# An expert bias product of 128 rows, and passes of one block that prepare one block only

## The diff under test

`bparts`, `pickf` and `pick` become 128 rows tall, with zeros below row 64, so that the bias product contracts over 128 rows. The semaphores of the x blocks are split in one set for A and one for B. A pass of one block gathers only block A (its gather counts for both) and counts B's semaphores up without the work. Block B of a pass of two blocks is no longer transposed at the end of the pass before but behind item 0 of block A in its own pass, and the first items go A0, transposes of B, A1, B0, B1.

```diff
-        bparts = sb("bparts", [2 * E, 2 * FF], R32)
-        pickf = sb("pickf", [2 * E, E])
+        bparts = sb("bparts", [P, 2 * FF], R32)
+        pickf = sb("pickf", [P, E])
...
-            link(v.tensor_copy(bparts[:], bgu[:]))
+            link(v.memset(pickf[:], 0.0))
+            link(v.memset(bparts[2 * E:P, :].bitcast(F32), 0.0))
+            link(v.tensor_copy(bparts[0:2 * E, :], bgu[:]))
...
-        pick = sb("pick", [2 * E, P], R32)
+        pick = sb("pick", [P, P], R32)
...
-            def gather():
+            def gather(nb):
-                for b in range(2):
+                for b in range(nb):
...
-                        .then_inc(ev("gathered"), 16)
+                        .then_inc(ev("gathered"), 16 if nb == 2 else 32)
...
+                if nb == 1:
+                    pe.sem_inc(ev("xB_trans"), 2)
                 for n in range(NI):
...
+                    if n == 1 and nb == 2:
+                        pe.wait_ge(ev("lo_made"), ps_ * NI + NRAW + 2)
+                        item(1, 0)
+                        item(0, 1)
+                        item(1, 1)
+                        continue
                     pe.wait_ge(ev("lo_made"), ps_ * NI + NRAW + n + 1)
+                    if n == 0 and nb == 2:
+                        item(0, 0)
+                        x_transposes(ps_, 1)
+                        continue
                     for b in range(nb):
                         item(n, b)
...
-                    if n >= 10:
-                        x_transposes(ps_ + 1, n - 10)
+                        x_transposes(ps_ + 1, 0)
...
# ScalarE
-                    split({"raw": 16 * (ps_ * (NI // NRAW) + m // NRAW + 1), "mm": ps_ * 24 + 2 * (m - NHL) + 4}, m)
+                    after_b = 1 if nb == 2 and m == NHL else 0
+                    split({"raw": 16 * (ps_ * (NI // NRAW) + m // NRAW + 1),
+                           "mm": ps_ * 24 + 2 * (m - NHL) + 4 + after_b}, m)
+                if nb == 1:
+                    act.sem_inc(ev("xB_hi"), 2)
                 for n in range(NI):
                     ahead(n)
+                    if n == 0 and nb == 2:
+                        x_split(ps_, 1)
...
-                        x_split(ps_ + 1, n - 10)
+                        if n == 10:
+                            x_split(ps_ + 1, 0)
...
# VectorE
+                if nb == 1:
+                    dve.sem_inc(ev("xB_lo"), 2)
                 for n in range(NI):
                     ahead(n)
+                    if n == 0 and nb == 2:
+                        x_rest(ps_, 1)
...
-                    if n >= 10:
-                        x_rest(ps_ + 1, n - 10)
+                    if n == 10:
+                        x_rest(ps_ + 1, 0)
```

More of the change, by code:

```diff
@@ L1487, in body @@
                 pool.wait_ge(ev("ids"), ps_ * 32 + 32)
-                pool.wait_ge(ev("x_trans"), ps_ * 4 + 4)
+                pool.wait_ge(ev("xA_trans"), ps_ * 2 + 2)
+                pool.wait_ge(ev("xB_trans"), ps_ * 2 + 2)
                 turn()
-                gather()
+                gather(nb)
                 pool.wait_ge(ev("y_made"), ps_ * 4 + 4)
@@ L1513, in _ @@
             total = over_passes(pool, "pool_pass", body)
-            pool.wait_ge(ev("x_trans"), total * 4 + 4)
+            pool.wait_ge(ev("xA_trans"), total * 2 + 2)
+            pool.wait_ge(ev("xB_trans"), total * 2 + 2)
             turn()
-            gather()
+            gather(1)
             pool.wait_ge(ev("y_made"), total * 4 + 4)
@@ L1534, in x_transposes @@
                     if b:
-                        pe.wait_ge(ev("x_lo"), ps_ * 4 + 1 + half)
+                        pe.wait_ge(ev("xA_lo"), ps_ * 2 + 1 + half)
                         turn()
@@ L1539, in x_transposes @@
                         last = t.transpose(t_bank(half)[:, k * P:(k + 1) * P], xg[b][:, kk * P:(kk + 1) * P], ident[:])
-                    last.then_inc(ev("x_trans"), 1)
+                    last.then_inc(ev("xB_trans" if b else "xA_trans"), 1)
             def body(e, nb, ps_, row0):
@@ L1550, in item @@
                         if n < 2:
-                            pe.wait_ge(ev("x_lo" if part == 2 else "x_hi"), ps_ * 4 + 2 * b + n + 1)
+                            pe.wait_ge(ev(f"x{'AB'[b]}_{'lo' if part == 2 else 'hi'}"), ps_ * 2 + n + 1)
                         elif n >= 8 and part != 1:
@@ L1571, in a_transposes @@
                         if p == 0:
-                            pe.wait_ge(ev("x_lo"), ps_ * 4 + 4)
+                            pe.wait_ge(ev("xA_lo"), ps_ * 2 + 2)
+                            pe.wait_ge(ev("xB_lo"), ps_ * 2 + 2)
                         before = p - (1 if nb == 2 else 2)
@@ L1596, in body @@
                         turn()
-                    if n >= 10:
-                        x_transposes(ps_ + 1, n - 10)
-            pe.sem_inc(ev("x_trans"), 4)
+                        x_transposes(ps_ + 1, 0)
+            pe.sem_inc(ev("xA_trans"), 2)
+            pe.sem_inc(ev("xB_trans"), 2)
             pe.sem_inc(ev("mm_done"), 2)
             pe.wait_ge(ev("gathered"), 32)
-            for b in range(2):
-                x_transposes(0, b)
+            x_transposes(0, 0)
             over_passes(pe, "pe_pass", body)
@@ L1621, in x_split @@
                 for half in range(2):
-                    act.wait_ge(ev("x_trans"), ps_ * 4 + 2 * b + half + 5)
+                    act.wait_ge(ev("xB_trans" if b else "xA_trans"), ps_ * 2 + half + 3)
                     a.copy(xhi[b][:, half * KH:(half + 1) * KH].rearrange("p k n -> p (k n)"), t_bank(half))\
-                        .then_inc(ev("x_hi"), 1)
+                        .then_inc(ev("xB_hi" if b else "xA_hi"), 1)
             def body(e, nb, ps_, row0):
@@ L1635, in body @@
                         for b in range(nb):
-                            act.wait_ge(ev("mm_done"), ps_ * 24 + 2 * n + b + 3)
+                            early = 1 if nb == 2 and n == 1 and b == 0 else 0
+                            act.wait_ge(ev("mm_done"), ps_ * 24 + 2 * n + b + 3 - early)
                             step(a.activation(sg[b][:, p % 2], mm_bank(p, b)[:, 0:PC:2], ACT.Sigmoid, scale=ALPHA),
@@ L1657, in _ @@
                 split({"raw": 16 * (n // NRAW + 1), "mm": None}, n)
-                if n in (1, 2):
-                    x_split(0, n - 1)
+                if n == 1:
+                    x_split(0, 0)
             over_passes(act, "act_pass", body)
@@ L1674, in x_rest @@
                 for half in range(2):
-                    dve.wait_ge(ev("x_hi"), ps_ * 4 + 2 * b + half + 1)
+                    dve.wait_ge(ev("xB_hi" if b else "xA_hi"), ps_ * 2 + half + 1)
                     hs = slice(half * KH, (half + 1) * KH)
@@ L1678, in x_rest @@
                                     xhi[b][:, hs].rearrange("p k n -> p (k n)").bitcast(F32), ALU.subtract)\
-                        .then_inc(ev("x_lo"), 1)
+                        .then_inc(ev("xB_lo" if b else "xA_lo"), 1)
             def body(e, nb, ps_, row0):
@@ L1684, in ahead @@
                     split(m, ps_ * NI + m + 1)
-                v.tensor_copy(pick[:], pickf[:, bass.ds(e, 1)].broadcast_to([2 * E, P])).then_inc(ev("picked"), 1)
+                v.tensor_copy(pick[:], pickf[:, bass.ds(e, 1)].broadcast_to([P, P])).then_inc(ev("picked"), 1)
                 def product(p, b):
@@ L1724, in _ @@
                 split(n, n + 1)
-                if n in (1, 2):
-                    x_rest(0, n - 1)
+                if n == 1:
+                    x_rest(0, 0)
             over_passes(dve, "dve_pass", body)
```

## The computation

```python
gu = xblk @ w_gu[e] + b_gu[e]                  # (128,1024) @ (1024,2048)
gate = jnp.minimum(gu[:, 0::2], 7.0)
up = jnp.clip(gu[:, 1::2], -7.0, 7.0)
act = (up + 1.0) * gate * jax.nn.sigmoid(1.702 * gate)
yb = act @ w_dn[e] + b_dn[e]                   # (128,1024) @ (1024,1024)
y = y.at[row_tok].add(yb * row_w[:, None])     # 1024 tokens, each with 4 of 32 experts
```

## Baseline

| what | value |
|---|---|
| median of 3 runs | 3344.61 us |
| the profiled execution: its span in the trace | 3340.6 us |
| TensorE busy, share of the span | 3011.3 us, 90% |
| VectorE, ScalarE, GpSimd busy | 53%, 46%, 21% |
| experts stage, 1433 to 3304 us: TensorE busy, granted clock | 1806.75 of 1871 us, 0.99 |
| matmuls of whi by xhi in block A, in block B (32 in a pass) | 1024, 480: 32 passes, 15 of them with two blocks |
| TensorE in 1425 to 3305 us waited for VectorE's product am | 32.0 us, 17 times, longest 3.0 |
| ... for ScalarE's xhi of block B | 14.2 us, 12 times, longest 1.3 |
| ... for VectorE's wlo | 10.8 us, 5 times, longest 2.3 |
| ... for nothing that the profile shows ("issue") | 8.2 us, 2 times |
| ... for VectorE's xlo of block A | 1.4 us, 4 times |
| 1 MB weight load, issue to landing (median) | 5.8 us for w_gu, 5.6 us for w_down |

### One profiled run, no edit

The page is one execution under the profiler, slowest core; times in us unless marked ns, Lnnn a source line. Parts: engine busy times, 40 slices in busy tenths (PEclk is TensorE's granted clock), DMA queues, the critical chain, the costliest instruction groups (busy, mean ns, idle before and its releaser), DMA issues. The chain is left out here.

```text
span 3340.6 us, 44055 instructions
## 1 busy us (share of the span) xinstructions
PE 3011.3 (90%) x14276; PEld 2457.8 (74%) x14277; DVE 1762.5 (53%) x2202; ACT 1536.6 (46%) x1936; POOL 691.8 (21%) x605
## 2 busy tenths in 40 slices
PE   6979979799797997489999999999999999999995
PEld 5978869788697886267777777777777677777774
DVE  3263123540235502476656886677665885755564
ACT  3443133541235511065454774566544774544464
POOL 4421214313144030410011211122101111111010
PEclk9968989779897798589999999999999999999997
DMA  4202433115231033486656996789665995755574
GB/s 107 79 26 63 133 102 105 29 39 158 83 100 52 26 112 126 170 288 220 214 189 201 333 336 198 245 271 320 211 228 187 320 326 200 262 185 193 186 266 163
DMA packets 398988, 589.08 MB, mean 176 GB/s; under 512 B 29632, under 2 KB 177600, under 8 KB 398816
## 3 DMA queue, kind: packets, MB, share of 16 engines
q1 hardware_dynamic: 376800, 536.07, 48.0%
q0 software_dynamic: 22080, 51.58, 6.0%
HBM read 552.51 MB, written 52.87 MB: 181 GB/s over the span
## 5 line engine op out<-in xcount | busy, mean ns | idle before, releaser
L1669 DVE TENSOR_TENSOR wlo<-raw,whi 128x2048 fp32r<-128x2048 f32 x389 | 889.4, 2291 | 329.0 <-ACT whi L1617 328.6
L1617 ACT CAST whi<-raw 128x2048 fp32r<-128x2048 f32 x389 | 741.1, 1910 | 158.9 <-DMA raw<-exp_w_gu 80.1
L406 POOL TENSOR_TENSOR ring_parts<-ring,ring_parts 128x1024 fp32r<-128x1024 f32 x120 | 287.0, 2397 | 716.5 <-ACTq L725 716.5
L1557 PE MATMUL eps<-whi,xhiA 128*128 128x512 f32 x1024 | 305.8, 421 | 33.2 <-ACT xhiB L1623 14.2
L927 PE MATMUL ps<-xrow_parts,ring_parts 128*128 128x384 f32 x1728 | 320.6, 338 | 0.7 <-ACTq L729 0.7
L1480 POOL DMA_INDIRECT sum_rows<-yA,toA x33 | 53.5, 1623 | 1215.1 <-ACT yB L1653 802.6
L927 PEld LDWEIGHTS ps<-xrow_parts,ring_parts 128*128 128x128 f32 x1728 | 300.7, 188 | 4.2 <-issue 1.5
L1557 PE MATMUL eps<-wlo,xhiA 128*128 128x512 f32 x1024 | 283.6, 400 | 0.0
L1557 PE MATMUL eps<-whi,xloA 128*128 128x512 f32 x1024 | 280.0, 396 | 0.0
L750 ACT CAST ring_parts<-ring 128x1024 fp32r<-128x1024 f32 x120 | 125.7, 1048 | 314.7 <-DMA ring<-w_in 309.8
L1557 PEld LDWEIGHTS eps<-whi,xhiA 128*128 128x128 f32 x1024 | 178.1, 191 | 87.9 <-issue 44.5
(11 more groups left out here) (368 smaller groups left out, 4671.4 us busy)
## 6 DMA issues: line engine op xcount, KB each, us to landing
raw<-exp_w_gu SPq DMA_DIRECT2D x261, 1024.0 KB, 5.8
raw<-exp_w_down SPq DMA_DIRECT2D x128, 1024.0 KB, 5.6
ring<-w_in SPq DMA_DIRECT2D x120, 512.0 KB, 3.8
ring<-w_out SPq DMA_DIRECT2D x12, 1024.0 KB, 7.6
xrow<-rows SPq DMA_DIRECT2D x7, 1536.0 KB, 7.7
ring<-w_branch_hg SPq DMA_DIRECT2D x12, 512.0 KB, 3.4
ring<-w_branch_ml SPq DMA_DIRECT2D x12, 512.0 KB, 3.4
h_rows<-region SPq DMA_DIRECT2D x3, 1536.0 KB, 12.4
```

Source lines behind the costliest of these rows:

```text
L406: g.tensor_tensor(lo_part(n), raw_part(n), hi_part(n).bitcast(F32), ALU.subtract)\
L1557: last = t.matmul(o, (lo if part == 2 else hi)[:, kk], (wlo if part == 1 else whi)[:, n % NHL, k], start=kh == 0 and part == 0 and k == 0, ...
L1617: a.copy(whi[:, n % NHL], raw[:, n % NRAW]).then_inc(ev("hi_made"), 1)
L1669: v.tensor_tensor(wlo[:, n % NHL], raw[:, n % NRAW], whi[:, n % NHL].bitcast(F32), ALU.subtract)\
```

## Expected

The prediction took TensorE as the limit in the experts stage, busy 1806.75 of 1871 us. It summed 73 + 17 + 8 = 98 us saved, less 12 given back: 3344.6 - 98 + 12 = 3259 us, range 3236 to 3296.

## On the chip

Faster: a run takes 2.6% less time than it did.

| | before | after |
|---|---|---|
| median | 3344.71 us (3342.06 to 3346.79, 4 runs) | 3257.22 us (3248.93 to 3264.87, 4 runs) |
| ratio | 1 | 0.9741 (95%: 0.9721 to 0.9762) |
| span of the profiled execution | 3340.6 us | 3247.3 us |

The kernel became 87.5 us faster, 2.6%. The forecast was 3259 us. The profiled execution of after is the fastest of its four, so the traces differ by 93.3 us.

The account below looks back on a forecast made before the run.

Parts of the forecast that it names:

- A 64-row product costs 0.39 us more than an ordinary matmul: Experts stage, TensorE: a bias matmul costs 0.62 us against 0.23; the other 0.39 is the 128-to-64-row change, removed by padding.
- With 188 of them that is 73 us, all on TensorE: Experts stage: padding all 188 bias matmuls to 128 rows saves 73 us of TensorE time.
- The one-block passes might run into their weight loads: Single-pass stretches: DMA share is already 0.92 at 310 GB/s, so a pass shortened by 3 us may hit its loads.
- The waits for VectorE's product should stay at 32 us: TensorE's waits for VectorE's product, 32 us over 17 single passes, should stay unchanged.
- 8 us for that: Two-block passes: transposes between two items of block A should cover the copy of block B, whose waits sum to 14.2 us.
- 17 us for block B's transposes: The 17 single-block passes lose eight transposes of block B, about 0.98 us each time, or 17 us.
- The 25 us of both terms: Block B's part of the saving: 17 us of dropped transposes and 8 us of covered copy waits.
- The 12 us of giving back: Zeroing of the padding, the reordering and limits such as weight loads may give back about 12 us.
- The way to the other side: 0.39 us belongs to operands and stays; late block B split costs 45 us against 25 saved: 3365 us; slower 0.04.

## Afterwards

### Why the sum was right and its terms were not

The forecast was 98 us of gain less 12 us given back, 3259 us; 3257.22 us was measured, 87.5 us less than before. The main cause: TensorE sets the pace in the 15 two-block passes of experts, and there each of the 8 bias products became 0.38 to 0.39 us cheaper, since products of 64 rows among matmuls of 128 no longer stand in the stream. The padding alone gave 48 us. The other part, that one-block passes prepare one block and two-block passes transpose their block B between two items of block A, alone gave 40 us.

**A 64-row product costs 0.39 us more than an ordinary matmul, and that is the change of row count: right.** Twelve matmuls with one fell from 3.37 to 2.99 us. Issued twice in a row, the second product of 64 rows added only 0.25 us, near the 0.23 of any matmul, so the price is paid on the way from 128 rows to 64 and back. Before, the 64-row weight load started together with its matmul, after 0.36 us without a load; padded, it starts 0.22 us ahead. The Trainium skill, "TensorE: Matmul & The Clock Gate", section "Why this matters for your kernels", has a single matmul of 32 rows take the same time as one of 128. Here the second of two 64-row products agrees (0.25 us), and the single one among 128-row matmuls does not (0.62 us); the measurement decides.

**"With 188 of them that is 73 us, all on TensorE": this step failed.** The padding alone gave 48 us. A term found on TensorE was multiplied over passes in which TensorE isn't the limit. The stage as a whole has TensorE busy for 97% of its time, and that average hid the 17 one-block passes. There the time between two transposes of am was 6.55 us before and is 6.55 us after. It is the length of a loop through four steps: the transposes of am, ScalarE's copy of them and the weight tile behind it, VectorE's rest of that tile (2.29 us), and three product steps of VectorE. TensorE's own work in that time was about 6.4 us with the 64-row product and is 6.0 us without. (With a second 64-row product in each place, 0.25 us more, the transposes came 6.60 to 6.64 us apart; with VectorE relieved they come 5.99 us apart.) So the two had been nearly level, and the saved 0.38 us turned into a wait of 0.4 us for am. All in all these waits rose from 32.0 us in 17 to 71.1 us in 63. Single passes one behind the other took 41.93 us before and 41.97 us with the padding alone.

**The one-block passes might run into their weight loads: the limit was there, but it was another one.** The DMA share of 0.92 pointed to the loads. With one VectorE instruction of 0.42 us taken out of each piece of a one-block pass, the transposes came 5.99 us apart, the waits for am fell from 71.1 to 46.5 us, and the kernel took 3229.25 us, 28 us less, with the same loads. A busy DMA whose queue waits for buffers isn't the limit: the queue's own waits for VectorE's wlo were 1482 us before and 1409 us after.

**The waits for VectorE's product should stay at 32 us: wrong**, for the same reason.

**The item behind block B's transposes "waited 1.07 us for the copy of block B", and 8 us for that: this step failed too.** The profile names the copy, but the item is one of block A and doesn't use it, and behind a two-block pass it started 0.16 us after the copy had begun, long before its end. The gap was TensorE's sequencer. Block B's transposes at the end of a one-block pass waited for VectorE's rest of block A, and from the end of that rest to the first item of the next pass it took 2.85 to 3.04 us in all 17 cases, for closing the loop and reading the next pass counts. The five gaps that the profile puts down to wlo, 10.8 us, for which the forecast had no term, are the same gap and come under the same rule. So it was not the place between two items of block A that took the gaps away, but that one-block passes no longer transpose block B. Two-block passes behind two-block ones had no gap and gained nothing by this part (74.64 and 74.65 us); behind one-block passes they gained 1.4 us.

**17 us for block B's transposes: right in size. The 25 us of both terms: too small.** Alone this part gave 40 us. Transposes of block B fell from 264 to 120, 18 groups at 0.98 us, and 25.0 us of gaps and 1.4 us of waits for xlo went. That makes 44 us on TensorE, of which single passes give some back: their waits for am rose by 14.5 us, to 46.5 us, with this part alone. Some 5 us came at the two ends of the stage. Some 4 us of the 38.9 between these two traces stay without an account.

**The 12 us of giving back: of the named causes little is seen.** The reordering, by which block B is split late, does hold two-block passes, but by 0.38 us in 6 of them and about 0.2 us in 9, 4 us together. The zeroing isn't seen: the first transposes come 1.7 us earlier than before.

So three errors met: 25 us too much for the padding, 15 too little for block B, and an allowance of 12 us for things that were part of the first error or cost little. The sum was out by 2 us, which is luck.

The way to the other side, a price of 0.39 us that belongs to the operands and stays, and 3 us of delay in each two-block pass, came out on neither point: the price went with the padding, and the delay is 0.2 to 0.4 us.

### What to carry to other kernels

Multiply a saving only over the passes in which its engine sets the pace. Split the stage into its kinds of pass, and in each look at the distance between one repeated event and what it waits for. An engine that shows no wait can still be level with a loop of the others, and what is taken from it then counts only down to the length of that loop: here 0.4 us was saved, and 0.4 us of waiting took its place. Where products with a short contraction stand singly among full ones, look at their weight loads: one that starts with its matmul instead of ahead of it costs more than the zeros that would fill it up. And before a wait is put into a sum, see whether the instruction that waited uses what it is said to wait for, and whether it ever started before that was done. If so, look at what the engine's sequencer did in the gap.

### What the runs showed of the hardware

The price of a change of row count on TensorE: a 64-row float32 product among 128-row ones took 0.62 us of the stream, the same product next to another of 64 rows 0.25 us, and filled with zeros to 128 rows 0.24 us.

The turn of a loop on TensorE: from the end of the last thing that its sequencer waited for at the end of a one-block pass to the first matmul of the next pass 2.85 to 3.04 us, 17 times of 17, with two reads of a count of 0.3 us each in it. It left TensorE idle for 1.07 to 2.25 us each time. Behind two-block passes, where the sequencer wasn't held up in this way, the same two reads left no gap.

The granted clock falls within passes, in stretches that no average of the stage shows (0.99 in both). Two stretches, each behind the first wait for am of a one-block pass that follows a two-block one; the columns are the stretch, its us, busy us of TensorE, weight loads, VectorE, ScalarE and GpSimd, granted clock, DMA share, GB/s. The kernel before, where TensorE had waited 3.02 us:

```profile
1831.80:1837.00 5.20, 5.13 (x16) 3.52 (x16) 4.66 (x3) 2.17 (x2) 1.20 (x2) 0.67 0.99 345
```

The kernel after, where it had waited 3.45 us:

```profile
1812.50:1818.00 5.50, 5.35 (x25) 4.47 (x26) 5.17 (x5) 4.04 (x4) 1.20 (x2) 1.00 1.02 357
```

In the first the clock went to its lower level, 1.2 GHz, for part of the stretch, and TensorE started 16 matmuls and transposes in it; in the second it stayed at 2.4 GHz and started 25. The lower level held for about two groups of four matmuls. In the kernel before a one-block pass behind a two-block one took 45.02 us without a fall and 46.40 to 46.45 with one, 1.4 us more; in the kernel after it took 43.94 to 43.97 and 44.96 to 44.99, 1.0 us more. So with waits of one kind and nearly one length the clock fell in one pass and not in another. By the matmul groups that last over 1.25 us, 9 passes of the profiled execution of before have such falls (the first pass left out), in which TensorE was busy some 16 us longer, 6 of that of after, 9 us, and 11 of the one with VectorE relieved, 18 us. The passes grew by less than that, as waits for am took up a part. It is some 7 us of the 93.3 us between the traces, and it fits that the medians differ by only 87.5. It may also be why four runs of the kernel after spread over 16 us (3248.93 to 3264.87), with a mean clock of 0.924 and 0.923 in the two short ones and 0.916 and 0.919 in the two long ones. That was not tried: only one of them has a trace.
